# Embedding product moved to the second expert quad; router logits by token tile; half a down unit loaded ahead

## The edit

- `p` and `w_ple_proj` are loaded after the first quad's scatter, into `x_sb` and `pool_area`, and the product is computed in the second quad, between the up product and the turn of `hidden`. Before, both stood in `h_sb` and `bias_area` from the attention stage on.
- The logits are computed straight in rows: eight matmuls of `hT` against `router` (now 40 columns) for each tile. Before, they were computed turned, in two halves, copied to SBUF, and then turned and added by a second product with `stacked`.
- Tile 1's turned rows are copied by VectorE alone, in both halves, and one half of its squares is summed there too. Before, ScalarE copied one half and did all squares.
- Two of the four blocks of the last down part of the first quad (`HALF_EARLY`) go to `v_area` and `hT`; the early gate part's blocks are issued at other moments, one of them from GpSimd's queue.
- `stay_warm` matmuls take TensorE's place of the embedding during routing.

```diff
+HALF_EARLY, HALF = 11, 2
-SECOND_HALF = 64
-LOGIT_ROWS = SECOND_HALF + GROUPS + EXPERTS
-        w_ple_sb = bias_area[:, :].rearrange("p (c n) -> p c n", c=2)
+        half_early_place = [v_area[:, :], hT[:, 0:4, :].rearrange("p c t -> p (c t)")]
+        w_ple_sb = pool_area[:, 768:2816].rearrange("p (c n) -> p c n", c=2)
+        pT = x_sb[:, 0, 512:1024].rearrange("p (c t) -> p c t", c=2)
+        p_sb = x_sb[:, 0, 0:512].rearrange("p (t n) -> p t n", t=TILES)
...
# SyncE
+                    if stage == "first" and u == HALF_EARLY:
+                        sp.dma_start(expert_unit(position % RING)[:, HALF:, :], w_down[quad0 + q, part][:, HALF:, :]
+                                     ).then_inc(arrived[position % RING], 16)
...
             load_step(0, 0, slot_in, ring_free, 0, in_ring[:RING], "first")
 
+            sp.wait_ge(attn_ps, HEADS // 2)
+            load_early(sp, 1, (0, 1), second_early_in)
+            load_half_early(sp, 0)
             for t in range(TILES):
                 sp.wait_ge(summed, 2 * t + 2)
                 load_early(sp, 2, (t,), third_early_in_sp)
-            sp.wait_ge(squared, squares(1, 1) + 2)
-            load_early(sp, 1, (0,), second_early_in)
-            sp.wait_ge(logitsT_ps, 1)
+            sp.wait_ge(logits_ps, TILES)
             load_early(sp, 1, (2,), second_early_in)
-            sp.wait_ge(ple_ps, 2 * TILES)
-            load_early(sp, 1, (1, 3), second_early_in)
+            load_half_early(sp, 1)
             load_step(0, 0, slot_in, ring_free, 0, in_ring[RING:], "first")
# GpSimd
-            pool.dma_start(p_sb, p_dram).then_inc(p_in, 16)
...
             load_early(pool, 0, (2, 3), first_early_in)
-            pool.dma_start(w_ple_sb, w_ple).then_inc(w_ple_in, 16)
+            load_early(pool, 1, (3,), second_early_in_pool)
             load_early(pool, 2, (2, 3), third_early_in)
             pool.wait_ge(main_s["scattered"], 2)
             pool.dma_start(g_final_row, a["g_final"].rearrange("(o n) -> o n", o=1)).then_inc(gain_row_in, 16)
+            pool.dma_start(p_sb, p_dram).then_inc(p_in, 16)
+            pool.dma_start(w_ple_sb, w_ple).then_inc(w_ple_in, 16)
# VectorE
             base_of(1, 0)
-            for t in range(TILES):
-                turned_out(1, t, 5 + 2 * t, hT, 1)
-            base_of(1, 1)
+            turned_out(1, 0, 5, hT, 1)
+            dve.wait_ge(summed, 2 * TILES)
+            done(dve.tensor_tensor_reduce(square_dump_vec, half_of(h_sb, 1, 1), half_of(h_sb, 1, 1), 1.0, 0.0, ALU.mult,
+                                          ALU.add, sum_sq[:, sum_column(1, 1, 1):sum_column(1, 1, 1) + 1]))
+            dve.tensor_scalar(base[:, 3:4], sum_sq[:, sum_column(1, 1, 1):sum_column(1, 1, 1) + 1], 1.0 / D, EPS,
+                              ALU.mult, ALU.add).then_inc(based, 1)
+            for half in (1, 0):
+                turned_out(1, 1, 6 + half, hT, half)
...
-            dve.tensor_copy(logitsT, psum[0:LOGIT_ROWS, 6, 0:SEQ]).then_inc(logitsT_sb, 1)
-            dve.wait_ge(logits_ps, 1)
             for t in range(TILES):
+                dve.wait_ge(logits_ps, t + 1)
                 last = dve.scalar_tensor_tensor(out=logits[:, t, 0:LOGIT_COLS],
-                                                in0=psum[:, 7, 64 * t:64 * t + LOGIT_COLS],
+                                                in0=psum[:, 5 - t, 0:LOGIT_COLS],
# ScalarE
-            for t in range(TILES):
-                square(1, 0, t, half_of(h_sb, 0, t), summed, 2)
-                turned_out(1, t, 4 + 2 * t, hT, 0)
+            square(1, 0, 0, half_of(h_sb, 0, 0), summed, 2)
+            turned_out(1, 0, 4, hT, 0)
+            square(1, 0, 1, half_of(h_sb, 0, 1), summed, 2)
+            square(1, 1, 0, half_of(h_sb, 1, 0), summed, 4)
...
# TensorE
-            for c in range(4):
-                for part in range(2):
-                    last = pe.matmul(psum[SECOND_HALF * part:SECOND_HALF * part + GROUPS + EXPERTS, 6, 0:SEQ],
-                                     router[:, 4 * part + c, :], hT[:, 4 * part + c, :],
-                                     start=(c == 0), stop=(c == 3), skip_group_check=True)
-            last.then_inc(logitsT_ps, 1)
-            embed(0, 0, 1)
-            pe.wait_ge(logitsT_sb, 1)
-            for t in range(TILES):
-                last = pe.matmul(psum[:, 7, 64 * t:64 * t + LOGIT_COLS], logitsT[:, t * P:(t + 1) * P],
-                                 stacked, start=True, stop=True)
+            def logits_of(t, c, start, stop):
+                return pe.matmul(psum[:, 5 - t, 0:LOGIT_COLS], hT[:, c, t * P:(t + 1) * P], router[:, c, :],
+                                 start=start, stop=stop)
+            pe.wait_ge(turned_act, TILES + 1)
+            pe.wait_ge(turned_vec, TILES + 1)
+            for c in range(8):
+                last = logits_of(0, c, c == 0, c == 7)
             last.then_inc(logits_ps, 1)
-            embed(0, 1, 0)
-            embed(0, 1, 1)
-            embed(1, 0, 0)
-            embed(1, 0, 1)
-            embed(1, 1, 0)
+            for half in (1, 0):
+                pe.wait_ge(turned_vec, TILES + (2 if half else 3))
+                for c in range(4 * half, 4 * half + 4):
+                    last = logits_of(1, c, c == 4, c == 3)
+            last.then_inc(logits_ps, 1)
+            stay_warm(0, 28)
             pe.wait_ge(chosen, 1)
...
-            embed(1, 1, 1)
+            stay_warm(0, 4)
...
                         pe.wait_ge(gain_ready, 1)
+                        embed()
                     pe.wait_ge(s["hid_ready"], n + 1)
...
-                    if first_quad and q == 0:
-                        pe.wait_ge(ple_sb, 2 * TILES)
```

More of the change, by code:

```diff
@@ L110, in layer_kernel @@
         pool_scale = sbuf("pool_scale_sb", POOL_GROUPS)
-        router = ctx.enter_context(nc.sbuf_tensor("router", [P, 8, GROUPS + EXPERTS], F32))
+        router = ctx.enter_context(nc.sbuf_tensor("router", [P, 8, LOGIT_COLS], F32))
         router_bias = sbuf("router_bias", LOGIT_COLS)
@@ L123, in layer_kernel @@
         row_inv = ctx.enter_context(nc.sbuf_tensor("row_inv", [P, TILES, HEADS], F32))
-        routing = sbuf("routing", 12 * TILES * EXPERTS)
+        routing = sbuf("routing", 720)
         tiny = ctx.enter_context(nc.sbuf_tensor("tiny", [P, 16, TILES], F32))
@@ L136, in layer_kernel @@
         edge = consts[:, C_EDGE:C_KEPT].rearrange("p (g t) -> p g t", g=POOL_GROUPS)
-        small = routing[:, :].rearrange("p (i t e) -> p i t e", i=12, t=TILES)
+        small = routing[:, 0:640].rearrange("p (i t e) -> p i t e", i=10, t=TILES)
         r1_sb = routing[:, 0:32]
@@ L147, in layer_kernel @@
         best_all = routing[:, 640:640 + TILES * LOGIT_COLS].rearrange("p (t g e) -> p t g e", t=TILES, e=GROUP_EXPERTS)
-        stacked = routing[0:LOGIT_ROWS, 448:448 + LOGIT_COLS]
-        logitsT = routing[0:LOGIT_ROWS, 512:768]
         qT = qk_area[:, 0:1024].rearrange("p (c t) -> p c t", c=4)
@@ L186, in layer_kernel @@
         g_final_row = attn_area[0:1, 1024:2048]
-        pT = attn_area[:, 1536:2048].rearrange("p (c t) -> p c t", c=2)
-        p_sb = h_sb[:, 0, 512:1024].rearrange("p (t n) -> p t n", t=TILES)
+        pT = x_sb[:, 0, 512:1024].rearrange("p (c t) -> p c t", c=2)
+        p_sb = x_sb[:, 0, 0:512].rearrange("p (t n) -> p t n", t=TILES)
+        square_dump = bias_area[:, 0:512]
+        square_dump_vec = bias_area[:, 512:1024]
         gateT = bias_area[:, :].rearrange("p (c t) -> p c t", c=8)
@@ L224, in layer_kernel @@
         probs_scaled, attn_ps, attnT_sb, mix_ps = map(sem, ("probs_scaled", "attn_ps", "attnT_sb", "mix_ps"))
-        logitsT_ps, logitsT_sb, logits_ps, exp_in, exp_out, chosen, rank_ps, routed = map(
-            sem, ("logitsT_ps", "logitsT_sb", "logits_ps", "exp_in", "exp_out", "chosen", "rank_ps", "routed"))
+        logits_ps, exp_in, exp_out, chosen, rank_ps, routed = map(
+            sem, ("logits_ps", "exp_in", "exp_out", "chosen", "rank_ps", "routed"))
         pT_ps, pT_sb, ple_ps, ple_sb = map(sem, ("pT_ps", "pT_sb", "ple_ps", "ple_sb"))
@@ L233, in layer_kernel @@
                  "scattered")
-        first_early_in, second_early_in, third_early_in, third_early_in_sp = map(
-            sem, ("first_early_in", "second_early_in", "third_early_in", "third_early_in_sp"))
+        first_early_in, second_early_in, second_early_in_pool, third_early_in, third_early_in_sp, half_early_in = map(
+            sem, ("first_early_in", "second_early_in", "second_early_in_pool", "third_early_in", "third_early_in_sp",
+                  "half_early_in"))
         w_in_u, w_in_qk, w_in_v = map(sem, ("w_in_first_u", "w_in_first_qk", "w_in_first_v"))
@@ L287, in load_early, with load_half_early @@
                     queue.dma_start(place, (w_gate, w_up)[kind][0, part][:, e, n * i:n * i + n]).then_inc(arrived, 16)
+        def load_half_early(queue, e):
+            queue.dma_start(half_early_place[e], w_down[0, HALF_EARLY % 4][:, e, :]).then_inc(half_early_in, 16)
         def broadcast(row):
```

(116 more changed lines are left out.)

## What the kernel has to compute

```python
x = x + concat(attention(q, k, v), pool_mixer(u)) @ W_out          # 256 tokens x 1024
# x = x + HierMoE(rms_norm(x)):
logits1 = hf @ w_r1 + b_r1                                         # 4 groups, top 1
logits2 = einsum('td,gde->tge', hf, w_r2) + b_r2                   # 8 experts of each group, top 2
for g in range(4):
    a = einsum('td,edf->tef', hf, w_gate[g])                       # every expert 1024 -> 512
    u = einsum('td,edf->tef', hf, w_up[g])
    hid = silu(a) * u * gates[:, g, :, None]
    y = y + einsum('tef,efd->td', hid, w_down[g])
gate = sigmoid(rms_norm(x) @ w_ple_gate)
x = x + (p @ w_ple_proj) * gate                                    # p: 256 tokens x 256, w_ple_proj: 256 x 1024
out = rms_norm(x, g_final)
```

## Where the time went without the edit

| | |
|---|---|
| median of 3 runs | 585.72 us (585.49 to 586.59) |
| the profiled execution: own time, span | 585.7 us, 583.6 us |
| busy: TensorE, VectorE, ScalarE, GpSimd | 440.1, 85.4, 74.4, 21.3 us |
| DMA moved | 223.75 MB, mean 383 GB/s over the span |
| chain that ended last | DMA 48%, PE 45%, SyncE's queue 2% |

### Its profile

The page is one execution under the profiler, slowest core; times in us unless marked ns, Lnnn a source line. Parts: engine busy times, 40 slices in busy tenths (PEclk is TensorE's granted clock), DMA queues, the critical chain, the costliest instruction groups (busy, mean ns, idle before and its releaser), DMA issues.

```text
span 583.6 us, 6436 instructions
## 1 busy us (share of the span) xinstructions
PE 440.1 (75%) x2711; PEld 217.7 (37%) x2711; DVE 85.4 (15%) x245; ACT 74.4 (13%) x197; POOL 21.3 (4%) x42
## 2 busy tenths in 40 slices
PE   9999999998946864487448754875475596778993
PEld 8886544542512331123112411231124141444551
DVE  2005341520100110011001000100013010011116
ACT  4001142620001000000000000000000000021116
POOL 0108001000000000000000000000000000000000
PEclk9999999999967886878787778777886887899998
DMA  8999959789999999999999999999999999999941
GB/s 318 407 311 354 414 218 357 286 298 411 431 424 428 428 428 429 427 427 426 431 427 429 427 428 428 430 430 428 427 427 427 426 428 428 376 360 361 361 163 72
DMA packets 43225, 223.75 MB, mean 383 GB/s; under 512 B 4432, under 2 KB 21504, under 8 KB 32576
## 3 DMA queue, kind: packets, MB, share of 16 engines
q1 hardware_dynamic: 41472, 217.80, 91.9%
q0 software_dynamic: 1568, 5.52, 2.6%
q10 hardware_dynamic: 160, 0.07, 0.0%
HBM read 222.32 MB, written 1.06 MB: 383 GB/s over the span
## 4 chain that ended last, share of the span: by engine, by line
DMA 48%; PE 45%; SPq 2%; issue 2%; DVE 1%; ACT 1%; DVEq 0%; ACTq 0%
DMA ring<-in_w_down 20%; DMA ring<-in_w_up 19%; PE psum L1312 11%; DMA ring<-in_w_gate 9%; PE psum L1072 7%; PE psum L1292 5%; PE psum L1127 5%; PE psum L1437 3%; PE psum L1076 2%; PE psum L1265 2%; PE psum L1051 1%; PE psum L1392 1%; SPq L369 1%; PE psum L1220 1%; PE psum L1489 1%
## 5 line engine op out<-in xcount | busy, mean ns | idle before, releaser
L1312 PE MATMUL psum<-ring,bias_area 128*32 128x512 f32 x896 | 127.9, 727 | 93.6 <-DMA ring<-in_w_down 41.3
L1312 PEld LDWEIGHTS psum<-ring,bias_area 128*32 128x32 f32 x896 | 33.3, 129 | 168.9 <-issue 168.0
L1072 PE MATMUL psum<-hT,ring 128*128 128x256 f32 x192 | 42.1, 380 | 0.0
L1265 PEld LDWEIGHTS psum<-pool_area,h_sb 128*128 128x128 f32 x256 | 34.8, 216 | 19.1 <-issue 17.7
L1265 PE MATMUL psum<-pool_area,h_sb 128*128 128x128 f32 x256 | 36.5, 303 | 6.8 <-issue 6.2
L1437 PE MATMUL psum<-ring,bias_area 128*32 128x512 f32 x256 | 33.0, 674 | 10.4 <-DMA ring<-in_w_up 6.3
L1072 PEld LDWEIGHTS psum<-hT,ring 128*128 128x128 f32 x192 | 36.3, 190 | 5.4 <-issue 0.4
L1489 PE MATMUL psum<-ring,bias_area 128*128 128x512 f32 (+1 forms) x80 | 30.6, 517 | 0.4 <-ACT bias_area L575 0.4
L1127 PE MATMUL psum<-ring,hT 128*128 128x512 f32 x64 | 29.5, 599 | 0.0
L1392 PE MATMUL psum<-qk_area,pool_area 128*128 128x512 f32 x48 | 22.0, 601 | 5.4 <-DVE qk_area L928 5.4
L1292 PE MATMUL psum<-ring,bias_area 128*32 128x512 f32 x208 | 24.1, 595 | 0.7 <-ACT bias_area L546 0.7
(11 more groups left out here) (199 smaller groups left out, 319.7 us busy)
## 6 DMA issues: line engine op xcount, KB each, us to landing
ring<-in_w_down SPq DMA_DIRECT2D x32, 2048.0 KB, 17.8
ring<-in_w_gate SPq DMA_DIRECT2D x31, 2048.0 KB, 18.9
ring<-in_w_up SPq DMA_DIRECT2D x30, 2048.0 KB, 19.4
ring<-in_w_in SPq DMA_DIRECT2D x3, 2048.0 KB, 18.2
ring<-in_w_out SPq DMA_DIRECT2D x2, 2048.0 KB, 10.0
ring<-in_w_ple_gate SPq DMA_DIRECT2D x4, 1024.0 KB, 14.4
x_sb<-in_x SPq DMA_DIRECT2D x2, 512.0 KB, 4.4
ring<-in_w_in SPq DMA_DIRECT2D x1, 1024.0 KB, 8.8
```

The lines of the kernel that those rows point to most:

```text
L1072: return pe.matmul(psum[:, chunk_bank[m], half:half + SEQ], w[c // 2][:, c % 2, P * m:P * m + P], hT[:, c, :], start=(c == 0 and m % 2 == ...
L1265: last = pe.matmul(psum[:, bank, P * (c % 4):P * (c % 4) + P], eighths(h_sb, t, c), select[:, t, :, :], start=(t == 0), stop=(t == 1))
L1312: last = pe.matmul(psum[SLOTS * e:SLOTS * e + SLOTS, bank, :], lhsT[:, SLOTS * e:SLOTS * e + SLOTS], slots[e][:, lo:lo + 512], start=start ...
```

## A guess before measuring

The weight stream was taken as the bound from about 125 us: 2.6 us gained by an earlier issue, 0.9 us back for bytes, 0.3 us off for a new gap, so -1.4 us: 584.3 us, from 583.0 to 585.6 us.

## Timing with the edit

Run time went up by 0.77%.

The changed kernel took 590.15 us (median of 4, 589.38 to 591.63) beside 585.61 us before: a ratio of 1.0077, 95% interval [1.0054, 1.0101], so 4.5 us slower. The profiled execution took 589.38 us with a span of 587.4 us, 3.8 us over that of before.

What follows compares the result with a forecast made beforehand.

Steps and rivals of the forecast that it cites:

- The bound: From about 125 us the weight stream bounds; the end moves by the first ring load's earlier issue less bytes added behind it.
- The warming: During routing: only 0.4 us of warming ahead of the gather was counted; no cost was given for warming between logits and ranks.
- the whole issue of the first ring load: Ring load issued at 121.66 us before, with the first gather's second half; claimed to come 2.6 us earlier in all.
- The logits: Routing, tile 1: logits computed straight in rows estimated ready at 109.6 us, 2.3 us earlier, including 0.44 us for turns of `p`.
- The four warming matmuls ahead of the gather: Ahead of the gather: 0.4 us of warming replaces the last embedding product of 1.10 us, worth 0.3 us more.
- The half unit's credit of 2.6 us: Behind the first ring load's issue: 0.5 unit (1.05 MB) no longer has to come, 2.6 us at 406 GB/s.
- The cost of the embedding's bytes: `p` and `w_ple_proj` (1.31 MB) join the full weight stream: about 3.2 us, perhaps 3.5 with small packets.
- The product in the second quad: About 6 us of TensorE before a 5.27 us wait for weights, next loads already queued: should cost nothing.
- the issue: First ring load's issue: 2.6 us earlier, from 2.3 us for the logits and 0.3 us for the shorter warming.
- a new gap: Between the early loads and the first ring load: 0.3 us taken off the gain.
- The forecast's strongest way to the other side: GpSimd queue's loads disturb the stream beyond their bytes, product delays slots' return: some 3 us, 587.3 us; slower given 0.11.

## Afterwards

### Why the prediction was wrong

The forecast was 1.4 us faster, 584.3 us in a range of 583.0 to 585.6 us; the change made the kernel 4.5 us slower, 590.15 us beside 585.61 us. The main cause is two things that the change puts where nothing hides them. The first is 1.31 MB of embedding loads, moved from the attention stage into the weight stream of the experts, which has no idle left: with these loads left out the kernel took 587.28 us, 2.9 us less. The second is a run of 28 warming matmuls between the router's logits and the ranks of the tokens, which outlasts the choice of the experts: with 16 of them it took 587.70 us, 2.45 us less. With 16 of them and without the loads it took 584.40 us, 1.5 us under the kernel before.

That the loads cost little in the attention stage is read from the trace and not shown: no run puts them back there. The kernel before had idle DMA time before and behind them (the larger one, 1.05 MB, was issued at 87.26 us; the last two columns are DMA share and GB/s):

```profile
80.00:85.00 5.00, 5.00 (x28) 2.47 (x27) 2.29 (x12) 2.11 (x7) 0.00 (x0) 1.00 0.14 52
100.00:105.00 5.00, 5.00 (x16) 2.32 (x15) 3.01 (x4) 0.93 (x3) 0.00 (x0) 1.00 0.30 119
```

In the changed kernel the second of these stretches moved 23 GB/s instead of 119: the room that the loads left stayed empty.

- **The bound: right.** The weight stream runs at 428 GB/s from 170 to 500 us in both kernels, and the end follows the moment from which it is full and the bytes behind it. The Trainium skill, "DMA: Bandwidth & Descriptors", section "Where 436 GB/s comes from", puts the ceiling of the ports at 435 GB/s; the trace's 428 GB/s lies just under it. The DMA share of that stretch is 1.01 in both traces, so extra bytes there lengthen the stream.
- **The warming: not priced, the largest step that failed.** The prediction counted only the four warming matmuls ahead of the gather, and never the 28 between the logits and the ranks. It took the whole issue of the first ring load to come 2.6 us earlier; it came 0.76 us later (122.42 us beside 121.66 us). Of these 3.4 us, 2.1 us are the ranks' wait: they came 0.32 us behind the choice before and 2.43 us behind it after, right at the end of 6.50 us of warming. With 16 matmuls, 3.82 us of warming, they came 0.05 us behind it. So filler in front of a matmul that matters was free here only as long as it ended before the wait that it fills. A 128x128 float32 matmul leaves two records and took 0.232 us here (6.50 us for 28). The price stood in the trace of before: the eight matmuls of that shape in half a gather took 1.95 us. The Trainium skill, "TensorE: Matmul & The Clock Gate", section "LDWEIGHTS (loading the stationary operand)", gives a weight load's nanoseconds as columns over 1.2; 128 columns are 107 ns, and an estimate from that page for the 56 loads is 6.0 us. The trace, 6.50 us, agrees within a tenth.
- **The logits: right in kind, too large in size.** Straight logits were to be ready at 109.6 us, 2.3 us earlier than before; they were ready at 110.52 us, 1.4 us earlier, which is 0.9 us of the 3.4 us. The forecast ended with VectorE's two copies, four short matmuls and one last copy. But TensorE had no pause from 106.55 us to the end of the sixteen products, so they and not the copies set the time. Each has only 40 moving columns but 128 stationary ones, and leaves two records; the 32 records took 3.66 us, about 0.11 us each, where the turned form's 16 records with 36 stationary columns took 1.92 us. With 16 warming matmuls and without the embedding's loads this advance is about what remains: the first ring load is issued at 120.10 us, 1.56 us earlier than before the change, and the kernel is 1.5 us faster.
- **The four warming matmuls ahead of the gather: wrong.** They were priced at 0.4 us and credited with 0.3 us. They took 1.14 us, as much as the embedding product of 1.10 us that they replace. This is another 0.3 us of the 3.4 us.
- **The half unit's credit of 2.6 us: wrong.** Half a down part (1.05 MB) loaded ahead was taken as 1.05 MB less behind the gap. But the second ring load is issued 5.03 us after the first in either kernel (121.66 to 126.69 us before, 122.42 to 127.45 us after), because TensorE gives back the next slot only when it has worked through another gate part. A whole first load of 2.1 MB takes about 5.1 us at 410 GB/s and just covers that; the half one ends early, and the stream idles until the second one. With 16 warming matmuls the kernel took 587.70 us with the half unit and 587.89 us without it.
- **The cost of the embedding's bytes: right.** 3.2 to 3.5 us were forecast for the 1.31 MB. Without the loads the time fell by 2.9 us with 28 warming matmuls and by 3.3 us with 16; 1.31 MB at 428 GB/s are 3.1 us. Only the credit that was set against them was not there.
- **The product in the second quad: free, as forecast, though twice as long.** It held TensorE for 11.6 us instead of the estimated 6. Sixteen records at the 0.43 us apart that the trace shows at a granted clock of 1.00 are 6.9 us already, and until about 193 us the granted clock was 0.50 (third column from the end of the lines below), where they stood 0.85 us apart; the rest is turns and waits for ScalarE's copies. It outlasts the wait of 5.27 us, but the queue holds four loads issued before it, and the stream does not notice: with the product left out and the loads kept, and 16 warming matmuls, the kernel took 587.89 us beside 587.70 us.

```profile
187.40:193.00 5.60, 4.88 (x9) 2.41 (x10) 0.00 (x0) 0.59 (x1) 0.00 (x0) 0.50 1.01 429
193.00:199.10 6.10, 5.42 (x14) 2.12 (x12) 0.00 (x0) 2.34 (x4) 0.00 (x0) 0.98 1.00 427
```

The sum can be put right with these: the forecast -1.4 us, plus 3.4 us for the issue, plus 2.6 us for the half unit, less the 0.3 us that had been allowed for a new gap, is +4.3 us; measured were +4.5 us. The fit is closer than its terms: with the bytes at their measured 2.9 to 3.3 us instead of the 3.5 us of the forecast, the sum is +3.7 to +4.1 us. The profiled executions stand 3.7 us apart (589.38 and 585.7 us), the medians 4.5 us. The last 0.4 to 0.8 us of the medians stay open; the falls of the clock told below are a candidate. The forecast's strongest way to the other side named 587.3 us, by loads that cost more than their bytes and a product that delays the return of the slots; the runs show neither.

### What to carry to other kernels

Filler matmuls are queue entries like all others: price them by the records and the weight loads of the same shape in the trace, and end them before the wait they fill. Work that moves out of a gap into a stage where the DMA queues are full costs its bytes there in full, even if its arithmetic is free. Loading ahead pays only if the stream stays fed until the next slot comes back, so look at the second release, not only at the first.

### What the runs showed of the hardware

TensorE's clock can fall while the engine is almost always busy. In the profiled run of the changed kernel without the half unit, TensorE was busy 4.70 of 5 us from 105 to 110 us at a granted clock of 1.00 (third column from the end), with the logits' short products and the weight loads between them. Then the granted clock fell to 0.50, the level of 1.2 GHz, for about 3.4 us. The third row is the changed kernel's own profile, where it stayed at 1.00 behind the same 4.70 us of busy time:

```profile
105.00:110.00 5.00, 4.70 (x43) 4.64 (x43) 3.34 (x12) 3.99 (x12) 0.00 (x0) 1.00 0.92 345
110.00:113.00 3.00, 3.00 (x16) 3.00 (x16) 2.62 (x12) 0.00 (x0) 0.00 (x0) 0.50 1.03 414
110.00:113.00 3.00, 3.00 (x28) 3.00 (x28) 2.40 (x11) 0.00 (x0) 0.00 (x0) 1.00 1.03 415
```

With the fall, the 28 warming matmuls took 8.13 us instead of 6.50 us and the first ring load came 1.4 us later. Two other kernels show the same fall from about 110 us in their profiled runs: the one without the embedding's loads, and the one with 16 warming matmuls and without the product, where the 16 took 5.34 us instead of 3.82 us. The code up to that point is the same in all of them, but for the half unit's load, so it comes and goes. No run here shows what decides it. In these profiles it lengthened the warming by 1.5 to 1.6 us, which may be part of why the change's runs spread over 2.3 us.
